# Attention scores as three fp32r products of split queries and keys, with the splitting on GpSimd

## What was changed

GpSimd now writes, for each block, a high part of the queries and of the keys (a copy into an fp32r tile) and a low part (the original less the high part). Each low part waits for its high part. The queries are staged in the first unit of a block, the keys in the second. The scores are three fp32r products for each key head (high by high, high by low, low by high) in place of one fp32 product; the two heads alternate within each product. In the route stage, the loads of w_out that are split at the same tile share one semaphore, and each split waits for all loads of its group.

```diff
@@ -652,8 +652,10 @@
         total = sb("total", [P, GROUP, N_KV])
         inverse = sb("inverse", [P, GROUP, N_KV])
         pT = two("pT", [P, 4, N_KV, P])
-        q_block = two("q_block", [P, GROUP, P])
-        k_band = two("k_band", [P, KEYS])
+        q_high = two("q_high", [P, GROUP, P], F32R)
+        q_low = two("q_low", [P, GROUP, P], F32R)
+        k_high = two("k_high", [P, KEYS], F32R)
+        k_low = two("k_low", [P, KEYS], F32R)
         v_band = two("v_band", [P, 3, KV])
         v_meta = sb("v_meta_rows", [P, KV])
         s_ps = ctx.enter_context(nc.psum_tensor("attend_s_ps", [P, 2 * N_KV, 512], F32))
@@ -667,6 +669,8 @@
         sink_loaded = sem("sink_loaded")
         meta_staged = sem("meta_staged")
         q_staged = sem("q_staged")
+        k_staged = sem("k_staged")
+        low_begun = sem("low_begun")
         v_staged = sem("v_staged")
         scores_ready = sem("scores_ready")
         top_ready = sem("top_ready")
@@ -733,11 +737,25 @@
                 pool.iota(dist_i[:, META:], pattern=[[1, BAND]], base=-P, channel_multiplier=-1) \
                     .then_inc(dist_made, 1)
 
-                def stage(b, bp):
+                def stage_q(b, bp):
 
                     wait(pool, scores_ready, b * GROUP - GROUP)
-                    pool.tensor_copy(q_block[bp][:, :, :], k.qT[:, :, ds(b * P, P)]).then_inc(q_staged, 1)
-                    pool.tensor_copy(k_band[bp][:, META:], k.kT[:, ds(b * P + META, BAND)]).then_inc(q_staged, 1)
+                    q = k.qT[:, :, ds(b * P, P)]
+                    pool.tensor_copy(q_high[bp][:, :, :], q).then_inc(q_staged, 1)
+                    pool.wait_ge(q_staged, b * 2 + 1)
+                    pool.sem_inc(low_begun, 1)
+                    pool.tensor_tensor(q_low[bp][:, :, :], q, q_high[bp][:, :, :].bitcast(F32), ALU.subtract) \
+                        .then_inc(q_staged, 1)
+
+                def stage_k(b, bp):
+
+                    wait(pool, scores_ready, b * GROUP - GROUP)
+                    band = k.kT[:, ds(b * P + META, BAND)]
+                    pool.tensor_copy(k_high[bp][:, META:], band).then_inc(k_staged, 1)
+                    pool.wait_ge(k_staged, b * 2 + 1)
+                    pool.sem_inc(low_begun, 1)
+                    pool.tensor_tensor(k_low[bp][:, META:], band, k_high[bp][:, META:].bitcast(F32), ALU.subtract) \
+                        .then_inc(k_staged, 1)
 
                 def stage_v(b, bp):
 
@@ -745,10 +763,14 @@
                     pool.tensor_copy(v_band[bp][:, :, :], k.v[:, ds(b, 3), :]).then_inc(v_staged, 1)
 
                 for s in range(2):
-                    pool.tensor_copy(k_band[s][:, 0:META], k.kT[:, 0:META]).then_inc(meta_staged, 1)
-                stage(0, 0)
+                    pool.tensor_copy(k_high[s][:, 0:META], k.kT[:, 0:META]).then_inc(meta_staged, 1)
                 pool.memset(v_meta[:, :], 0.0).then_inc(meta_staged, 1)
                 pool.wait_ge(meta_staged, 3)
+                for s in range(2):
+                    pool.tensor_tensor(k_low[s][:, 0:META], k.kT[:, 0:META], k_high[s][:, 0:META].bitcast(F32),
+                                       ALU.subtract).then_inc(meta_staged, 1)
+                stage_q(0, 0)
+                stage_k(0, 0)
                 pool.tensor_copy(v_meta[0:META, :], k.v_meta[:, :]).then_inc(meta_staged, 1)
                 stage_v(0, 0)
                 pool.iota(empty[:, :, 0].rearrange("p (two n) -> p two n", two=2), pattern=[[0, 2], [1, PASS]], base=SEQ,
@@ -768,8 +790,10 @@
 
                     if isinstance(b, int) and b + 1 == BLOCKS:
                         return
-                    if i == 1:
-                        stage(b + 1, 1 - bp)
+                    if i == 0:
+                        stage_q(b + 1, 1 - bp)
+                    elif i == 1:
+                        stage_k(b + 1, 1 - bp)
                     elif i == 3:
                         stage_v(b + 1, 1 - bp)
 
@@ -786,12 +810,14 @@
                 def score(u, b, i, bp):
                     if i == 0:
                         pe.wait_ge(q_staged, b * 2 + 2)
+                        pe.wait_ge(k_staged, b * 2 + 2)
 
                     wait(pe, exp_done, u - 1)
                     at = [s_ps[:, i % 2 * N_KV + g, :] for g in range(N_KV)]
-                    for g in range(N_KV):
-                        nc.tensor.matmul(at[g][:, 0:KEYS], q_block[bp][half[g], i, :], k_band[bp][half[g], :],
-                                         start=True, stop=False)
+                    for n, (q, keys) in enumerate(((q_high, k_high), (q_high, k_low), (q_low, k_high))):
+                        for g in range(N_KV):
+                            nc.tensor.matmul(at[g][:, 0:KEYS], q[bp][half[g], i, :], keys[bp][half[g], :],
+                                             start=n == 0, stop=False)
                     outer = isinstance(b, int) and b in (0, BLOCKS - 1)
                     if isinstance(b, int) and b == 0:
                         pe.wait_ge(bias_made, N_KV * (i + 1))
@@ -819,7 +845,7 @@
 
                 def value(u, b, i, bp):
                     if isinstance(u, int) and u == 0:
-                        pe.wait_ge(meta_staged, 4)
+                        pe.wait_ge(meta_staged, 6)
                     if i == 0:
                         pe.wait_ge(v_staged, b + 1)
                     if i % 2 == 0:
@@ -833,7 +859,7 @@
                             mm = nc.tensor.matmul(to[half[g], :], v_j, pT[i % 2][:, j, g, :], start=j == 0, stop=j == 3)
                     mm.then_inc(o_ready, 1)
 
-                pe.wait_ge(meta_staged, 2)
+                pe.wait_ge(meta_staged, 5)
                 units(pe, [(0, score), (4, value), (3, turn)])
 
             @block.scalar
@@ -1000,7 +1026,12 @@
         lg_ps = ctx.enter_context(nc.psum_tensor("route_lg_ps", [P, 512], F32))
         mv_ps = ctx.enter_context(nc.psum_tensor("route_mv_ps", [P, 512], F32))
 
-        w_loaded = [sem(f"w_loaded{kk}") for kk in range(KD)]
+        W_STEPS = [[], [0], [1, 2], [3, 4], [5, 6], [7]]
+        w_loaded = {}
+        for step in W_STEPS[1:]:
+            w_loaded.update(dict.fromkeys(step, sem(f"w_loaded{step[0]}")))
+        w_parts = {kk: 16 * sum(N_KV if other < GROUP else 1 for step in W_STEPS if kk in step for other in step)
+                   for kk in range(KD)}
         w_high_ready = sem("w_high_ready")
         w_high_odd = sem("w_high_odd")
         w_low_even = sem("w_low_even")
@@ -1054,7 +1085,6 @@
         x = a["x"][0]
         w_attn = a["w_out"][0, 0:ATTN].rearrange("(g i d) n -> g i d n", g=N_KV, d=HEAD)
         w_conv = a["w_out"][0, ATTN:].rearrange("(c p) n -> c p n", p=P)
-        W_STEPS = [[], [0], [1, 2], [3, 4], [5, 6], [7]]
 
         b_low = slice(2 * EXPERTS, 3 * EXPERTS)
         b_raw = x_t[0]
@@ -1214,7 +1244,7 @@
                 def weight_high(t, par, m):
                     for kk in weights_at(t):
                         if kk % 2 == 0:
-                            act.wait_ge(w_loaded[kk], 32 if kk < GROUP else 16)
+                            act.wait_ge(w_loaded[kk], w_parts[kk])
                             nc.scalar.activation(w_high[:, kk, :], w_raw[kk][:, :], ACT.Copy).then_inc(w_high_ready, 1)
 
                 pipeline(act, TILES, [(9, copy_gates), (3, root_conv), (8, copy_turned), (6, split_high), (7, square),
@@ -1431,7 +1461,7 @@
                 def weight_parts(t, par, m):
                     for kk in weights_at(t):
                         if kk % 2 == 1:
-                            dve.wait_ge(w_loaded[kk], 32 if kk < GROUP else 16)
+                            dve.wait_ge(w_loaded[kk], w_parts[kk])
                             nc.vector.tensor_copy(w_high[:, kk, :], w_raw[kk][:, :]).then_inc(w_high_odd, 1)
                         else:
                             dve.wait_ge(w_high_ready, kk // 2 + 1)
```

## The program it belongs to

```python
def windowed_attention(q, k, v, sink):
    ...
    s_win = jnp.einsum('bnqhgd,bnkhd->bhgnqk', qb, kwin).astype(jnp.float32) * scale
    s_meta = jnp.einsum('bnqhgd,bmhd->bhgnqm', qb, km).astype(jnp.float32) * scale
    ...
    s_win = jnp.where(valid, s_win - alibi, NEG_INF)
    sink_col = jnp.broadcast_to(sink_f[None, :, :, None, None, None], s_win.shape[:-1] + (1,))
    p = jax.nn.softmax(jnp.concatenate([s_meta, s_win, sink_col], axis=-1), axis=-1)
    ...

def reference(...):
    ...
    attn = windowed_attention(q, k, v, attn_sink[l])
    conv = conv_group(u, dw_w[l], dw_b[l], conv_ln_g[l], conv_ln_b[l])
    h = h + jnp.concatenate([attn, conv], axis=-1) @ w_out[l]
```

## Where the time went without the edit

| | before |
|---|---|
| median of 3 runs | 3571.49 us |
| profiled execution, own time | 3573.76 us |
| its span | 3572.2 us |
| TensorE busy | 3444.2 us (96%) |
| VectorE busy | 2285.4 us (64%) |
| ScalarE busy | 1628.6 us (46%) |
| GpSimd busy | 859.0 us (24%) |
| first and last score product begin | 466.3 us, 698.2 us |

### One profiled run, no edit

One profiled execution on the slowest core, in us unless ns is written; L12 is line 12 of the kernel. 1 busy time (PEld: TensorE's weight loads), 2 busy tenths in 40 slices (PEclk: granted clock), 3 DMA queues, 4 the chain that ended last, 5 costly groups with the idle time before them and its releaser, 6 DMA issues.

```text
span 3572.2 us, 61467 instructions
## 1 busy us (share of the span) xinstructions
PE 3444.2 (96%) x22018; PEld 3063.9 (86%) x22018; DVE 2285.4 (64%) x3068; ACT 1628.6 (46%) x2336; POOL 859.0 (24%) x817
## 2 busy tenths in 40 slices
PE   8999989979949999999999999999999999999998
PEld 6777766668838999999999999899999999999997
DVE  2389988657755555555556666566666676676775
ACT  2222269856623333343444444444444454454454
POOL 0000034324422222222222232212222322322222
PEclk9999989989969999999999999999999999999999
DMA  3000000032224555555556666566667667667666
GB/s 114 24 18 24 1 25 0 1 101 101 96 87 152 165 165 160 166 169 170 172 180 184 187 192 194 176 212 211 212 199 236 215 214 237 215 214 233 216 217 192
DMA packets 385384, 539.82 MB, mean 151 GB/s; under 512 B 22386, under 2 KB 288627, under 8 KB 385236
## 3 DMA queue, kind: packets, MB, share of 16 engines
q1 hardware_dynamic: 356516, 454.56, 38.6%
q0 software_dynamic: 25712, 82.50, 10.0%
q10 hardware_dynamic: 3040, 1.14, 0.2%
HBM read 478.74 MB, written 59.38 MB: 151 GB/s over the span
## 4 chain that ended last, share of the span: by engine, by line
PE 69%; DMA 0%; issue 0%; DVE 0%; ACT 0%; POOLq 0%; POOL 0%; ACTq 0%
PE experts_gu_ps L1887 15%; PE experts_gu_ps L1886 15%; PE experts_gu_ps L1888 15%; PE experts_dn_ps L1902 8%; PE experts_dn_ps L1900 8%; PE experts_dn_ps L1901 8%; PE experts_xt_ps L1865 2%; DMA experts_xs<-hn_rows,experts_index 0%; DMA experts_index<-slot_list 0%; DVE experts_wl L1934 0%; ACT experts_wh L1801 0%; POOL experts_xs L1738 0%; POOLq L1594 0%; POOLq L1602 0%; DVE experts_xl L1942 0%
## 5 line engine op out<-in xcount | busy, mean ns | idle before, releaser
L1886 PE MATMUL experts_gu_ps<-experts_xh,experts_wh 128*128 128x256 f32 (+12 forms) x4096 | 1185.7, 289 | 4.6 <-issue 3.0
L1887 PE MATMUL experts_gu_ps<-experts_xl,experts_wh 128*128 128x256 f32 (+12 forms) x4096 | 1186.3, 290 | 0.0
L1888 PE MATMUL experts_gu_ps<-experts_xh,experts_wl 128*128 128x256 f32 (+12 forms) x4096 | 1185.5, 289 | 0.0
L1934 DVE TENSOR_TENSOR experts_wl<-experts_raw,experts_wh 128x2048 fp32r<-128x2048 f32 x388 | 1012.1, 2616 | 193.4 <-ACT experts_wh L1801 193.4
L1886 PEld LDWEIGHTS experts_gu_ps<-experts_xh,experts_wh 128*128 128x128 f32 x4096 | 779.9, 190 | 6.6 <-issue 5.4
L1887 PEld LDWEIGHTS experts_gu_ps<-experts_xl,experts_wh 128*128 128x128 f32 x4096 | 780.2, 190 | 1.2
L1888 PEld LDWEIGHTS experts_gu_ps<-experts_xh,experts_wl 128*128 128x128 f32 x4096 | 779.8, 190 | 0.0
L1801 ACT ACTIVATE experts_wh<-experts_raw 128x2048 fp32r<-128x2048 f32 x388 | 740.3, 1908 | 9.7 <-DMA experts_raw<-in_w_gate_up 9.5
L1968 DVE TENSOR_SCALAR experts_g_act<-experts_gu_ps,bias_gu 128x256 f32<-128x256 f32 (+1 forms) x256 | 137.9, 539 | 633.0 <-PE experts_gu_ps L1888 633.0
L1830 ACT ACTIVATE experts_sg<-experts_g_act 128x256 f32<-128x256 f32 (+1 forms) x256 | 118.3, 462 | 860.0 <-DVE experts_g_act L1968 860.0
L1900 PE MATMUL experts_dn_ps<-experts_wh,experts_ah 128*128 128x512 f32 x1232 | 491.4, 399 | 0.0
(11 more groups left out here) (248 smaller groups left out, 3820.4 us busy)
## 6 DMA issues: line engine op xcount, KB each, us to landing
experts_raw<-in_w_gate_up SPq DMA_DIRECT2D x520, 512.0 KB, 4.4
experts_raw<-in_w_down SPq DMA_DIRECT2D x256, 512.0 KB, 4.7
project_x_rows<-in_x SPq DMA_DIRECT2D x16, 512.0 KB, 3.6
route_x_t<-in_x SPq DMA_DIRECT2D x16, 512.0 KB, 4.1
hn_rows<-route_hn SPq DMA_DIRECT2D x16, 512.0 KB, 2.9
out<-route_h2b SPq DMA_DIRECT2D x16, 512.0 KB, 2.6
project_w_in<-in_w_in SPq DMA_DIRECT2D x8, 896.0 KB, 8.8
hn_rows<-attend_zeros SPq DMA_DIRECT2D x3, 512.0 KB
```

The lines of the kernel that those rows point to most:

```text
L1886: nc.tensor.matmul(o, h[:, kk, at], xh[:, kk, 0:width], start=kk == 0, stop=False)
L1887: nc.tensor.matmul(o, h[:, kk, at], xl[:, kk, 0:width], start=False, stop=False)
L1888: mm = nc.tensor.matmul(o, lo[:, kk, at], xh[:, kk, 0:width], start=False, stop=kk == KD - 1)
L1934: nc.vector.tensor_tensor(wl[c % 3][:, ks, :], raw[(2 * c + part) % 3][:, :, :], wh[c % 3][:, ks, :].bitcast(F32), ALU.subtract) \
```

## Forecast, written ahead of the run

The prediction took TensorE to bound attention narrowly, ScalarE close behind. Late sums cost 18 to 30 us over 15 blocks, less a few us returned: +20 us, giving 3591 us, range 3570 to 3610.

## Timing with the edit

The edit hardly moved the run time (+0.46%).

The changed kernel took 3589.34 us (median of 5, 3586.89 to 3589.95) where the kernel before took 3570.96 us in the same comparison: ratio 1.0046, 95% interval 1.0032 to 1.0061, so 11 to 22 us slower.

A forecast was written before the change was run, and what follows sets the result against it.

The forecast's parts named there:

- TensorE sets the pace, but narrowly, with ScalarE close behind: In attention, TensorE busy 19.50 of 20 us, ScalarE 18.70; a faster TensorE alone could win at most 4%, some 10 us.
- Three fp32r products save 0.1 to 0.3 us a unit: Attention's score products: three fp32r for one fp32 were estimated to take 0.1 to 0.3 us off TensorE's 3.5 us unit.
- The first staging step has 2.8 us of staging, the second 1.8: GpSimd in a block's first two units: staging of 2.8 us, then 1.8 us, where one unit had 1.66 us.
- The late sums cost 1.2 to 2 us more a block, 18 to 30 us over 15 blocks: In attention, sums late behind GpSimd's staging were to add about 1.2 to 2 us a block, 18 to 30 us in all.
- A few us of this come back, by TensorE's gain and by the lighter units: In attention, TensorE's gain and the lighter units were to return a few us of the loss, leaving +20 us.
- the final +20 us: Whole kernel: 18 to 30 us lost in attention, less a few us returned, forecast as +20 us.
- Grouped waits under 1 us: Route stage: the grouped waits for w_out were put at under 1 us.
- The way to the other side: Attention: the pipeline's lags absorb the late sums, TensorE's saving shows up to ScalarE's limit, 3563 us; chance of faster 0.11.

## Review

### Why the prediction was right, and where its terms were off

**The main cause.** The change is 18 us slower (3570.96 to 3589.34 us) because GpSimd splits the queries and keys between two small tasks of a unit, ahead of adding the sink to an older unit's sum. The late sum delays the reciprocal on VectorE, and ScalarE can't scale that unit's probabilities without it. Exchanging these two tasks in the changed kernel, with all the splitting kept, gave 3564.11 us, 25 us less; VectorE's wait for the sum fell from 42.7 to 3.3 us and ScalarE's for the reciprocal from 27.1 to 0.5 us. With the splitting alone, and the scores still one fp32 product, attention ended at 720.2 us, as late as with the whole change (719.8; 700.6 before).

**TensorE sets the pace, but narrowly, with ScalarE close behind: right.** TensorE was busy for 19.50 of 20 us and ScalarE for 18.70. With the late sum gone, both are full in a stretch of the split kernel: 20.00 and 19.84 us. The late sum had a small share in the pace already: putting the sum first in the kernel before shortened attention from 225.5 to 220.7 us.

**Three fp32r products save 0.1 to 0.3 us a unit: right, at the low end.** The forecast gave this size without working it out. From the first score product to the bias product it is 0.75 us for three products and 0.87 us for one in fp32, so 0.12 us. Alone they moved the time from 3572.31 to 3568.68 us, with an interval that reaches no change, and attention from 225.5 to 221.2 us. The two heads of a pair overlap: the second pair begins 0.29 us and the third 0.47 us after the first, and these two took 0.34 to 0.35 us each, where the bias pair, of 400 columns as well but over all 128 rows, took 0.63 us. The Trainium skill, "TensorE: Matmul & The Clock Gate", Part 3, says that small products whose operands lie in different row groups run concurrently; by that a pair of heads should cost little more than one product, and the trace agrees.

**The first staging step has 2.8 us of staging, the second 1.8: the second was mis-sized.** The queries took 2.7 us as forecast. Their subtraction took 1465 ns on average, where 1.6 us was estimated from 3258 ns for 1024 columns; that was the slowest of four such subtractions in the kernel before, the others took 2340 to 2353 ns. The keys took 2.2 us: their copy was priced at 0.5 to 0.7 us and took 1.02 us on average. It had a step's start to itself now and fell beside the convolution's taps; in the kernel with the tasks exchanged, where it ran later in the step, it took 0.50 us. Two taps took 2.91 us with a GpSimd subtraction of 1.52 us inside them, against 1.45 us in the steps without one. The tap has two inputs in SBUF. The Trainium skill, "SBUF — State Buffer", section "Who interferes with whom", says that a VectorE instruction with two SBUF inputs contends with a GpSimd instruction that reads SBUF. The runs agree.

**The late sums cost 1.2 to 2 us more a block, 18 to 30 us over 15 blocks: right.** In the two traces the first unit's step of these 15 blocks grew by 15.4 us together (about 1.0 us each) and the second's by 8.0 us (0.5 us each): 23.4 us, or 1.6 us a block.

**A few us of this come back, by TensorE's gain and by the lighter units: right in size, but hardly by TensorE.** The lighter units gave back 5 us, so attention took 18.3 us more (243.8 us from its first to its last unit, 225.5 before). With the splitting and one fp32 product it took 244.9 us. So the quicker products returned about 1 us where the sum was late, and 3.5 us where it was not (220.7 to 217.2 us, with the sum first in both). While ScalarE waits for the sum, a quicker TensorE returns little. Why the third unit's step shrinks in every second block, with or without the products, was not looked into.

**What the sum left out.** Between the first output projection and the first expert product 4.8 us came back, a term that the forecast didn't have (last section). The profiled executions lie 15.2 us apart in span, the medians 18.4 us with an interval of 11 to 22 us. The mechanism and the size in attention were forecast; that the final +20 us came within 2 us of the medians is in part luck.

**Grouped waits under 1 us: not contradicted.** Alone they gave 3573.38 us beside 3572.31, a difference inside the noise, and the first output projection came 0.6 us later.

**The way to the other side** (nothing is held up, TensorE's saving shows up to ScalarE's limit, 3563 us) did not happen in this order of tasks. With the sum put first it nearly did: 3564.11 us.

**What stays open.** How the delay is shared between VectorE (the next maximum stands behind the reciprocal) and ScalarE (its own wait) is not settled. In the changed kernel's trace the chain through VectorE fills a query step of 4.75 us without a gap. But with the maximum put ahead, VectorE's wait fell to 3.4 us, ScalarE still waited 28.3 us and the time stayed at 3588.37 us; in that run the reciprocal came behind the maximum and the taps slowed, so it doesn't price either path by itself.

### What to carry to other kernels

An engine with low load can still set the pace if small tasks of a dependent chain are queued behind long ones in its fixed order: put the task somebody waits for first, and the bulk work after it. Look for the short wait that is already there (here 13 us in all) before adding work ahead of it; exchanging two tasks was worth 5.6 us without the change and 25 us with it. Price added work by where it runs, too: the same copy took 0.50 us in one place and 1.02 us in another. When the total waits of one engine vanish and the time doesn't move, another engine was waiting for the same thing.

### What the runs showed of the hardware

- Taps of the convolution on VectorE (two SBUF inputs and an SBUF output) and GpSimd's work slow each other. A single tap took up to 1789 ns in the kernel with the maximum first, against a median of 770 ns. GpSimd's subtraction for the queries took 1.28 us with no tap beside it (the changed kernel with the sum first) and 1.52 us inside two taps (with the maximum first). Its key copy took 0.50 us with no tap beside it and 1.05 us beside one in the changed kernel; with the maximum first it took 0.51 us beside a tap, but there the tap took 1.08 us.
- The first load of the experts' index (3 KB) landed after 7.26 us in the kernel before, where GpSimd issued it 0.8 us behind the first weight loads of SyncE, and after 3.92 us in the changed kernel, where it was issued just ahead of them (1078.73 and 1078.76 us). All four traced kernels with the splitting have this order and 3.84 to 3.96 us, with 326.1 to 328.2 us from the first output projection to the first expert product; the four without it have 6.14 to 7.69 us, and 330.3 to 332.2 us. The load accounts for most of the 4.8 us. Why the order of issue changed is not known, as no run changed it by itself.
- TensorE's granted clock stayed at 1.00, the 2.4 GHz level, from 500 to 700 us in both kernels, though TensorE's busy time there fell from 195.8 to 174.8 us in 200.
